# Moving two column subtractions of VectorE from behind a head's state steps to ahead of them

**Profile.** How to read it: one execution, slowest core, us unless ns; L and a number is a source line. 1 busy time by engine, 2 the same in 40 slices (tenths; PEclk the granted TensorE clock), 3 DMA queues, 4 the chain that set the end, 5 groups by cost and what they waited for, 6 DMA issues and landing times.

```text
span 2005.3 us, 26301 instructions
## 1 busy us (share of the span) xinstructions
PE 1942.9 (97%) x9450; PEld 1542.2 (77%) x9450; DVE 1067.1 (53%) x1899; ACT 884.0 (44%) x1756; POOL 175.4 (9%) x137
## 2 busy tenths in 40 slices
PE   7999999999999999999999889999999999989998
PEld 6788887768888888799999668888888774547763
DVE  4576576454343435757878655343435850046633
ACT  4755764453232333566767544232333621214430
POOL 0101102040000002100101040000002200001100
PEclk9999999999999999999999999999999999979999
DMA  6121214324322322331311114322322222110011
GB/s 196 43 77 65 70 42 147 105 85 141 111 84 85 124 84 84 84 85 43 84 42 64 64 64 162 111 84 85 124 84 84 74 77 90 61 42 1 0 42 42
DMA packets 117629, 162.35 MB, mean 81 GB/s; under 512 B 6085, under 2 KB 58147, under 8 KB 117539
## 3 DMA queue, kind: packets, MB, share of 16 engines
q1 hardware_dynamic: 116243, 156.43, 23.4%
q0 software_dynamic: 1296, 4.72, 0.7%
HBM read 159.03 MB, written 2.10 MB: 80 GB/s over the span
## 4 chain that ended last, share of the span: by engine, by line
PE 80%; DVE 8%; ACT 7%; DVEq 2%; issue 2%; DMA 0%; ACTq 0%; SPq 0%; POOLq 0%; POOL 0%
PE psum L908 40%; PE psum L683 10%; PE psum L1082 5%; PE psum L1257 5%; PE psum L648 4%; PE psum L871 3%; PE psum L1338 2%; PE psum L1292 2%; PE psum L1115 2%; PE psum L1305 2%; DVE w_lo L2202 1%; PE psum L832 1%; DVE z_lo L1992 1%; DVEq L2459 1%; ACT fT L1395 1%
## 5 line engine op out<-in xcount | busy, mean ns | idle before, releaser
L2202 DVE TENSOR_TENSOR w_lo<-slot,w_hi 128x512 fp32r<-128x512 f32 x304 | 213.6, 719 | 369.7 <-ACT w_hi L1564 369.6
L1564 ACT CAST w_hi<-slot 128x512 fp32r<-128x512 f32 x304 | 184.5, 621 | 425.0 <-PE psum L908 409.2
L908 PE MATMUL psum<-f_hi,w_hi 128*128 128x512 f32 x512 | 199.8, 390 | 3.5 <-DVE f_lo L2209 2.1
L908 PE MATMUL psum<-w_hi,hid_hi 128*128 128x512 f32 x512 | 199.5, 390 | 0.0
L908 PE MATMUL psum<-w_hi,hid_lo 128*128 128x512 f32 x512 | 199.2, 389 | 0.0
L908 PE MATMUL psum<-w_lo,hid_hi 128*128 128x512 f32 x512 | 199.2, 389 | 0.0
L908 PE MATMUL psum<-f_hi,w_lo 128*128 128x512 f32 x512 | 199.2, 389 | 0.0
L908 PE MATMUL psum<-f_lo,w_hi 128*128 128x512 f32 x512 | 199.2, 389 | 0.0
L648 PE MATMUL psum<-con,arena 128*128 128x128 f32 (+2 forms) x710 | 103.3, 283 | 15.6 <-ACT arena L1904 8.2
L2710 POOL TENSOR_TENSOR res<-rn,gb 128x1024 f32<-128x1024 f32 x16 | 41.9, 2616 | 859.4 <-DVE rn L2190 859.4
L908 PEld LDWEIGHTS psum<-f_hi,w_hi 128*128 128x128 f32 x512 | 96.1, 188 | 24.7 <-DVE f_lo L2209 2.9
(11 more groups left out here) (333 smaller groups left out, 4100.6 us busy)
## 6 DMA issues: line engine op xcount, KB each, us to landing
slot<-in_w_mlp SPq DMA_DIRECT2D x128, 512.0 KB, 5.8
slot<-in_w_ssd SPq DMA_DIRECT2D x32, 512.0 KB, 5.6
slot<-in_w_hgrn SPq DMA_DIRECT2D x32, 512.0 KB, 6.6
slot<-in_w_ssd_out SPq DMA_DIRECT2D x16, 512.0 KB, 6.1
slot<-in_w_gate SPq DMA_DIRECT2D x16, 512.0 KB, 5.2
gb<-in_w_ssd SPq DMA_DIRECT2D x8, 512.0 KB, 8.3
slot<-in_w_hgrn_out SPq DMA_DIRECT2D x8, 512.0 KB, 5.3
slot<-in_w_mla SPq DMA_DIRECT2D x8, 512.0 KB, 5.3
```

What stands on the lines that cost most here:

```text
L908: m = pe.matmul(psum[:, bank[c], cols or slice(0, HALF)], a, m_, start=opens and k == 0 and n_pass == 0, stop=closes and k == KD - 1 and n ...
L1564: act.copy(w_hi[:, k, :], as_k(slot_of(stage, n))[:, k, :]).then_inc(high_made, 1)
L2202: dve.tensor_tensor(w_lo[:, k, :], as_k(slot_of(stage, n))[:, k, :], w_hi[:, k, :].bitcast(F32), ALU.subtract).then_inc(low_made, 1)
```

**Starting point.**

- median of 3 runs: 2007.09 us (2007.05 to 2015.16)
- profiled execution: 2007.09 us, span 2005.3 us
- TensorE matmul busy: 1942.9 us (97% of the span)
- VectorE busy: 1067.1 us (53%)
- ScalarE busy: 884.0 us (44%)
- GpSimd busy: 175.4 us (9%)
- chain that ended last: PE 80%, DVE 8%, ACT 7%, DVEq 2%, issue 2%
- stage of the eight heads: about 877 to 1140 us from the span's start
- in it, 944.0 to 977.6: PE 32.95, PEld 30.85, DVE 26.47, ACT 24.05, POOL 2.73 us busy of 33.60; granted clock 1.00

**Task.**

```python
def hgrn2_mixer(u, w_in, lb, norm_w, w_out):
    q, fz, v, g = jnp.split(u @ w_in, 4, axis=-1)
    log_f = jnp.logaddexp(jnp.log(lb), jnp.log1p(-lb) + jax.nn.log_sigmoid(fz))
    k = (1.0 - lb) * jax.nn.sigmoid(-fz)
    ...
    def step(s_prev, inp):
        q_, kk, v_, b_ = inp                      # b_: cumulated log_f of the chunk
        dec = jnp.exp(jnp.where(mask, b_[:, :, None] - b_[:, None, :], -jnp.inf))
        scores = jnp.einsum('blhk,bshk,blshk->bhls', q_, kk, dec)
        o = einsum(scores, v_) + einsum(q_ * jnp.exp(b_), s_prev)
        s_new = jnp.exp(b_last)[..., None] * s_prev + einsum(kk * jnp.exp(b_last - b_), v_)
        return s_new, o
    ...
    o = rms_norm(o, norm_w) * jax.nn.silu(g)
    return o @ w_out
```

**Modification.** The two calls of `split_cols_low` for the pieces 0 and 1, which stood behind the three state steps, are called earlier: piece 0 behind the `take` of level 6 and ahead of the first two levels of the next head, piece 1 behind the `take` of level 7 and ahead of the state steps. VectorE's instructions are otherwise the same, and those of the other engines are unchanged.

```diff
                 dve.drain()
                 take(par, h, LEVELS - 1)
+                if splits:
+                    split_cols_low(par, h + 2, 0)
                 if not last:
                     first_levels(1 - par, h + 1)
                 dve.drain()
                 take(par, h, LEVELS)
+                if splits:
+                    split_cols_low(par, h + 2, 1)
                 for c in range(NT - 1):
                     b = full("hgrn", ("st", c), h)
                     if c:
                         ...
                     else:
                         dve.tensor_copy(state[:, 0, :], psum[:, b, 0:P]).then_inc(bank_free[b], 1)
                     dve.drain()
-                if splits:
-                    split_cols_low(par, h + 2, 0)
-                    split_cols_low(par, h + 2, 1)
                 if not last:
                     middle_levels(1 - par, h + 1)
```

**Outcome.** The edit cost 0.65% of the run time.

The changed kernel takes 2020.08 us (median of 10 runs, 2018.29 to 2028.4) against 2007.18 us for the kernel before (10 runs, 2004.67 to 2015.16): a ratio of 1.0065, 95% interval [1.0047, 1.0083], that is 9 to 17 us. The forecast was 2019.7 us.

What follows compares the result with a forecast made beforehand. It took the second mixer's heads as bound by a chain of waits over TensorE, ScalarE and VectorE; six heads x 2.1 = 12.6 us, so 2007.09 + 12.6 = 2019.7 us, range 2015.5 to 2022.5.

Steps and rivals of the forecast that it cites:

- the subtractions held nobody where they stood: Behind the third state step: low columns are wanted only after the output matmuls, so the 2.36 us of subtractions delayed no engine.
- The size, some 2.1 us a head and 12.6 us in all: Six of eight heads: first subtraction adds 1.18 us less some 0.2 us idle, second 1.18 us, delaying state copy and output.
- back to back: First state's copy 975.05 to 975.32, third state matmul 975.45, output 976.60: a later copy delays all by about 2.1 us.
- nothing behind takes the delay back: After the output: ScalarE's root waits for it, TensorE's next projections follow in order, VectorE's freed time falls in a wait.
- The way out named in the prediction: VectorE, free earlier behind the states, gives back 0.65 us per head: 8.7 us added, 2015.8 us; within 0.5% had 0.15.

**Why the prediction was right.**

- **The main cause.** Two subtractions of 1.21 us each, which VectorE did behind a head's state copies, were moved ahead of them, and VectorE runs its instructions in the program's order in every trace here. TensorE's third state matmul needs a bank that the copy of the first state frees, and so it stood 1.74 us in each of six heads where it had stood none; the head's output, which waits for the third state, came later, and all behind it. A head in the middle of the loop took 35.74 us instead of 33.61, and the six together 12.4 us more where the clock stayed full. The medians differ by 12.9 (2020.08 less 2007.18).
- **That the subtractions held nobody where they stood** held: with them left out altogether a head took 33.62 us. They had lain where VectorE would otherwise wait for ScalarE's root.
- **The size, some 2.1 us a head and 12.6 us in all,** was built from the duration of the two subtractions less a small idle time ahead of VectorE's last masked copy of the head's scores, put at 0.2 us. It measured 2.12 us in four heads and 1.97 in the first and the last of the six. The idle time shrank from 0.44 to 0.28 us. Each half alone showed its part: with one subtraction ahead of the next head's first levels a head took 0.98 us more, with one ahead of the states 1.15 us more. One thing the forecast had a little too tight: it took the copy of the first state, the third state matmul and the output as back to back. Before the change TensorE did not wait for the bank, and from the copy's end to the matmul it was 0.13 us. On the price of one subtraction the Trainium skill, "VectorE: DVE Perf Modes", section "The TRN2 errata", gives (N+151)/0.96 ns for a float32 add of two tensors; taken for a subtraction with N = 1024 that is an estimate of 1224 ns, and the trace agrees: the 14 of this size took 1221 ns on the mean before and 1212 after.
- **That nothing behind takes the delay back** held. The way out named in the prediction, that VectorE is free earlier and shortens TensorE's 0.65 us wait for a decay level, did not come: that wait was 0.57 to 0.68 us after in the six heads, and 0.56 to 0.65 before. Ahead of that level VectorE waits for ScalarE's cast of the next columns, 18.8 us in seven heads before and after, and ScalarE's root waits for the late output itself; VectorE's free time became 2.83 us of idle ahead of the reciprocal, where it was 0.34.
- **What the prediction did not have** is the clock. Behind three of the six waits in the profiled execution TensorE was granted 0.50 for about 3.4 us, which made these heads 1.63 us longer again, and that execution took 2025.46 us, above the upper end of the range (2022.5). With the wait filled by 1.64 us of unused matmuls the clock stayed at 1.00 in all six heads, and a head still took 35.74 us: the lateness of the states is a cost of its own, and the clock comes on top, in some executions. The Trainium skill, "TensorE: Matmul & The Clock Gate", Part 1, names two states of the engine's clock, full and half; the rows agree, with 1.00 and 0.50. How much of the median the clock makes was not settled: 12.4 us of late states account for nearly all of it without.
- **Luck.** That the median lies 0.4 us from the forecast is chance in part. The interval of the ratio allows 9 to 17 us, runs of one kernel lie 10 us apart, and four of the ten runs of the changed kernel took 2025.13 us and more, above the range; with two more of them the median would have lain above it too. What bears the forecast out closely is the time of the heads, 12.4 us against 12.6.

**What to carry to other kernels.**

Where an engine runs its instructions in the program's order, as VectorE did here, an operation with slack belongs behind the operations that another engine waits for, and where it costs nothing is seen in the idle time ahead of the next instruction: these subtractions lay in a wait for ScalarE, and moving them forward did not shorten that wait but made the output late. Before moving work earlier, follow what each operation behind it releases, bank releases too, and ask whether the work's own result is wanted any earlier: here it was wanted only behind the output. If a kernel's time varies by more than the effect, the time of one repeated unit in the trace (here one head, 34.58 to 34.60 us in the four middle heads with one subtraction moved) tells it to a few hundredths of a microsecond.

**What the hardware showed that was not expected.**

TensorE's clock fell to half behind some waits of 1.74 us and not behind others: in one execution three of six. Behind waits of some 0.36 us, 0.60 us and 0.90 us (six heads each, one execution each, in the kernels with the wait filled and with one subtraction moved) the granted clock stayed at 1.00. These are single executions, and why only some of the waits did it was not tried. In the attention layer, which no edit touched, one piece at the half clock lasted 27 us in one execution and 44 in another, and two executions of different kernels that had 41 and 44 us there took 5 us longer from that layer's start to the end than the one with 27.
